# Channel-by-channel scratch layout and PSUM layout for the convolution of a hybrid decoder layer

### What is the reference?

```python
# x: (4, 4096, 1024) f32; one layer
xn = rms_norm(x, g_mix_norm)
q, k, v, u = split(xn @ w_in)                 # 512, 512, 512, 1024 columns
attn = moba_attention(rope(q), rope(k), v)    # 8 heads x 64; own block of 256 keys + top 3 past blocks
a, g = split(u + b_glu)                       # 512 channels each
h = a * sigmoid(g)
h = causal_depthwise_conv(h, w_dw, 31 taps) + b_dw
conv = swish(layer_norm(h))
x = x + concat(attn, conv) @ w_out
x = x + square(relu(rms_norm(x) @ w_mlp_in)) @ w_mlp_out
out = rms_norm(x, g_final)
```

### What was edited?

The scratch holds h as [channel tile, partition, chunk, channel, block, 9 groups], so that the 8 groups of a channel stand next to each other. GpSimd makes that order with two copies for each of 16 tiles ("hp"), between VectorE's transpose and the store; the transpose's input and output have one buffer each instead of two. The load back is one run of 4,608 bytes for each partition. PSUM holds the 64 results of a channel side by side. The two buffers of tap matrices are cleared as fp32.

```diff
-    h_s = nc.dram_tensor("h_scratch", [4, 128, 8, 8, 32], BF16).ap()
+    h_s = nc.dram_tensor("h_scratch", [4, 128, 4, 576], BF16).ap()
...
-        HT = cv.get([128, 2, 8, 9, 32], BF16)
+        HT = cv.get([128, 2, 4, 576], BF16)
+        HTc = HT.rearrange("p a h (c i s) -> p a h c i s", c=32, i=2)
...
-                    bv = bank[bank_of[item]].rearrange("p (i s c) -> p i s c", i=8, c=8)
+                    bv = bank[bank_of[item]].rearrange("p (k h i s) -> p k h i s", k=8, h=4, i=2)
...
-                        dst = bv[:, :, :, k]
-                        pe.matmul(dst, lhsT=BD[:, (u // 2) % 2, cl % 16, 0, :], rhs=HT[:, ct % 2, :, 1:9, cl], start=True, stop=False)
-                        ins = pe.matmul(dst, lhsT=BD[:, (u // 2) % 2, cl % 16, 1, :], rhs=HT[:, ct % 2, :, 0:8, cl], start=False, stop=True)
+                        dst = bv[:, k]
+                        pe.matmul(dst, lhsT=BD[:, (u // 2) % 2, cl % 16, 0, :], rhs=HTc[:, ct % 2, :, cl, :, 1:9], start=True, stop=False)
+                        ins = pe.matmul(dst, lhsT=BD[:, (u // 2) % 2, cl % 16, 1, :], rhs=HTc[:, ct % 2, :, cl, :, 0:8], start=False, stop=True)
...
-                    v_bz.on(dve.memset(BD[:, 0].rearrange("p c a t -> p (c a t)"), 0.0))
+                    v_bz.on(dve.memset(BDw[:, 0], 0.0))          # the same bytes as fp32; BD[:, 1] likewise
...
-                    v_hc.on(dve.tensor_copy(out=HT[:, ct % 2, :, 0, :], in_=hal[:, ct]))
+                    v_hc.on(dve.tensor_copy(out=HTc[:, ct % 2, :, :, :, 0].rearrange("p h c i -> p h i c"),
+                                            in_=hal[:, ct].rearrange("p (h i) c -> p h i c", h=4)))
...
-                    ... in0=bank[bank_of[item]].rearrange("p (b c) -> p b c", c=8),
+                    ... in0=bank[bank_of[item]].rearrange("p (c b) -> p b c", c=8),
...
-                    if n >= 2:
-                        dve.wait_ge(v_hT.h, n - 1)
-                    v_ev.on(dve.scalar_tensor_tensor(out=hTb[:, n % 2, :], ...))
+                    if n >= 1:
+                        dve.wait_ge(v_hT.h, n)
+                    v_ev.on(dve.scalar_tensor_tensor(out=hTb, ...))
                     wait_read(dve, item)
-                    if n >= 2:
-                        dve.wait_ge(d_ht[n % 2].h, 16 * (n // 2))
-                    v_hT.on(dve.transpose(out=hTt[:, n % 2, :], in_=hTb[:, n % 2, :]))
+                    if n >= 1:
+                        dve.wait_ge(p_hp.h, n)
+                    v_hT.on(dve.transpose(out=hTt, in_=hTb))
...
+                elif kind == "hp":
+                    n = item[1]
+                    own_done(p_hp)
+                    pool.wait_ge(v_hT.h, n + 1)
+                    if n >= 2:
+                        pool.wait_ge(d_ht[n % 2].h, 16 * (n // 2))
+                    for i in range(2):
+                        ins = pool.tensor_copy(out=hTs[:, n % 2, :, i, 1:9], in_=hTt[:, 256 * i:256 * i + 256].rearrange("p (s c) -> p c s", c=32))
+                    p_hp.on(ins)
...
-                    sp.wait_ge(v_hT.h, n + 1)
-                    d_ht[n % 2].on(sp.dma_start(out=h_s[ct, :, 2 * c:2 * c + 2], in_=hTt[:, n % 2, :]), 16)
+                    sp.wait_ge(p_hp.h, n + 1)
+                    d_ht[n % 2].on(sp.dma_start(out=h_s[ct, :, c], in_=hTp[:, n % 2, :]), 16)
...
-                    d_hl[ct % 2].on(sp.dma_start(out=HT[:, ct % 2, :, 1:9, :], in_=h_s[ct]), 16)
+                    d_hl[ct % 2].on(sp.dma_start(out=HT[:, ct % 2], in_=h_s[ct]), 16)
```

More of the change, by code:

```diff
@@ L104, in build_program @@
         rc = sb("rc", [128, 2, 16])
-        BIG_BYTES = 222016
+        BIG_BYTES = 222080
         BIG = sb("BIG", [128, BIG_BYTES // 2], BF16)
@@ L195, in build_program @@
         sg = cv.get([128, 512], F32)
-        hTb = cv.get([128, 2, 512], BF16)
-        hTt = cv.get([128, 2, 512], BF16)
+        hTb = cv.get([128, 512], BF16)
+        hTt = cv.get([128, 512], BF16)
+        hTp = cv.get([128, 2, 576], BF16)
+        hTs = hTp.rearrange("p a (c i s) -> p a c i s", c=32, i=2)
         xrow = [BIG[:, (off_VF + o) // 2:(off_VF + o) // 2 + 2048].bitcast(F32) for o in (4160, 8256, 20800, 24896, 12480, 29120)]
@@ L222, in build_program @@
         BD = cv.get([128, 2, 16, 2, 128], BF16)
+        BDw = BIG[:, off_F // 2: off_F // 2 + 8192].bitcast(F32).rearrange("p (a t) -> p a t", a=2)
         WO = BIG[:, off_F // 2: off_F // 2 + 8192].rearrange("p (k c) -> p k c", k=8)
@@ L262, in build_program @@
         d_cs = [sem("d_cs%d" % i) for i in range(2)]
-        p_const, p_vv, p_rs, p_vone, v_half = sem("p_const"), sem("p_vv"), sem("p_rs"), sem("p_vone"), sem("v_half")
+        p_const, p_vv, p_rs, p_vone, p_hp, v_half = sem("p_const"), sem("p_vv"), sem("p_rs"), sem("p_vone"), sem("p_hp"), sem("v_half")
         a_sq, a_wc, v_wc, v_xn, t_tr = sem("a_sq"), sem("a_wc"), sem("v_wc"), sem("v_xn"), sem("t_tr")
@@ L386, in stage_groups @@
                 if job[1] == "a":
+                    G[min(n + 1, len(jobs))].append(("hp", glu_no[job]))
                     G[min(n + 2, len(jobs))].append(("hw", glu_no[job]))
@@ L409, in build_program @@
             job_half(0, 1, "Q", 2), ("km", 0), ("cw", 3, 1), job_half(1, 1, "Q", 2), ("oh",), ("bw", 0), ("qr", 0), job_half(0, 1, "Q", 3),
-            job_half(1, 1, "Q", 3), ("cw", 4, 0), ("tr", 9), ("gate", 0), ("mx", 0, 0), ("sq", 10), ("hw", 0), ("hw", 1), ("br", 0),
+            job_half(1, 1, "Q", 3), ("cw", 4, 0), ("tr", 9), ("gate", 0), ("mx", 0, 0), ("sq", 10), ("br", 0),
             job_half(0, 1, "g", 0), ("mx", 0, 1), ("cw", 4, 1), job_half(1, 1, "g", 0), ("mx", 0, 2), job_half(0, 1, "a", 0),
-            ("sq", 11), ("mx", 0, 3), ("ldx", 12), ("sel", 0), ("sc", 10), job_half(1, 1, "a", 0), ("hw", 2), ("von", 0),
-            job_half(0, 1, "g", 1), ("ldx", 13), job_half(1, 1, "g", 1), job_half(0, 1, "a", 1), ("bt", 0), ("sc", 11), job_half(1, 1, "a", 1),
+            ("sq", 11), ("mx", 0, 3), ("ldx", 12), ("sel", 0), ("sc", 10), job_half(1, 1, "a", 0), ("hp", 0), ("von", 0),
+            job_half(0, 1, "g", 1), ("ldx", 13), job_half(1, 1, "g", 1), job_half(0, 1, "a", 1), ("bt", 0), ("sc", 11), ("hw", 0), job_half(1, 1, "a", 1), ("hp", 1),
             ("tr", 10), job_half(0, 1, "g", 2), job_half(1, 1, "g", 2), job_half(0, 1, "a", 2),
-            job_half(1, 1, "a", 2), ("tr", 11), job_half(0, 1, "g", 3), job_half(1, 1, "g", 3), job_half(0, 1, "a", 3),
-            job_half(1, 1, "a", 3), ("hw", 3), ("ldx", 14), ("cs", 3), ("ldx", 15), ("ldx", 16),
+            job_half(1, 1, "a", 2), ("hw", 1), ("hp", 2), ("tr", 11), job_half(0, 1, "g", 3), job_half(1, 1, "g", 3), job_half(0, 1, "a", 3),
+            job_half(1, 1, "a", 3), ("hp", 3), ("hw", 2), ("hw", 3), ("ldx", 14), ("cs", 3), ("ldx", 15), ("ldx", 16),
         ]))
@@ L1037, in piece @@
                     dve.wait_ge(t_proj.h, len(JOBS))
-                    v_bz.on(dve.memset(BD[:, 0].rearrange("p c a t -> p (c a t)"), 0.0))
-                    v_bz.on(dve.memset(BD[:, 1].rearrange("p c a t -> p (c a t)"), 0.0))
+                    v_bz.on(dve.memset(BDw[:, 0], 0.0))
+                    v_bz.on(dve.memset(BDw[:, 1], 0.0))
                 elif kind == "bd":
@@ L1067, in piece @@
                         dve.wait_ge(v_hal.h, 4)
-                    v_ev.on(dve.tensor_tensor(out=yv[:, ct, :, 8 * g8:8 * g8 + 8], in0=bank[bank_of[item]].rearrange("p (b c) -> p b c", c=8),
+                    v_ev.on(dve.tensor_tensor(out=yv[:, ct, :, 8 * g8:8 * g8 + 8], in0=bank[bank_of[item]].rearrange("p (c b) -> p b c", c=8),
                                               in1=bdw[:, 32 * ct + 8 * g8:32 * ct + 8 * g8 + 8].unsqueeze(1).to_broadcast([128, 64, 8]),
@@ L1165, in job_evac @@
                     dve.wait_ge(v_u.h, n + 1)
-                    if n >= 2:
-                        dve.wait_ge(v_hT.h, n - 1)
-                    v_ev.on(dve.scalar_tensor_tensor(out=hTb[:, n % 2, :], in0=b, scalar=b_a[:, idx:idx + 1], in1=sg, op0=ALU.add, op1=ALU.mult))
+                    if n >= 1:
+                        dve.wait_ge(v_hT.h, n)
+                    v_ev.on(dve.scalar_tensor_tensor(out=hTb, in0=b, scalar=b_a[:, idx:idx + 1], in1=sg, op0=ALU.add, op1=ALU.mult))
                     wait_read(dve, item)
-                    if n >= 2:
-                        dve.wait_ge(d_ht[n % 2].h, 16 * (n // 2))
-                    v_hT.on(dve.transpose(out=hTt[:, n % 2, :], in_=hTb[:, n % 2, :]))
+                    if n >= 1:
+                        dve.wait_ge(p_hp.h, n)
+                    v_hT.on(dve.transpose(out=hTt, in_=hTb))
                 elif jk == "h":
@@ L1177, in job_evac @@
                     dve.wait_ge(v_u.h, n + 1)
-                    if idx < 2:
-                        dve.wait_ge(v_hT.h, n - 1)
-                    else:
-                        dve.wait_ge(v_hal.h, idx - 1)
-                    h4 = hTb[:, n % 2, 0:256]
+                    if idx < 1:
+                        dve.wait_ge(v_hT.h, 16)
+                    else:
```

(3 more changed lines are left out.)

### What does the profiler show before the change?

The page is one execution under the profiler, slowest core; times in us unless marked ns, Lnnn a source line. Parts: engine busy times, 40 slices in busy tenths (PEclk is TensorE's granted clock), DMA queues, the critical chain, the costliest instruction groups (busy, mean ns, idle before and its releaser), DMA issues.

```text
span 1084.5 us, 17679 instructions; the slowest of 8 cores (1078.7 to 1084.5 us)
## 1 busy us (share of the span) xinstructions
PE 1025.4 (95%) x5362; PEld 494.2 (46%) x5362; DVE 613.9 (57%) x966; ACT 529.8 (49%) x705; POOL 142.4 (13%) x189
## 2 busy tenths in 40 slices
PE   3989999999999999999889999999999999999995
PEld 2444545454544454774334444444444444444442
DVE  2765455434431246677945656565656565656587
ACT  5544356576766768778983432222222222222143
POOL 1111033002300102531421210000000000000022
PEclk9989999999999999999999999999999999999997
DMA  8988254234412215523397933131313131312034
GB/s 269 308 233 242 86 136 123 85 98 113 127 50 55 64 35 128 143 67 116 100 275 183 217 92 113 35 117 40 117 39 117 40 117 39 117 40 78 1 136 175
DMA packets 74986, 126.42 MB, mean 117 GB/s; under 512 B 24048, under 2 KB 41072, under 8 KB 74352
## 3 DMA queue, kind: packets, MB, share of 16 engines
q1 hardware_dynamic: 57712, 121.05, 37.0%
q10 hardware_dynamic: 17184, 4.25, 2.4%
HBM read 103.65 MB, written 17.37 MB: 112 GB/s over the span
## 4 chain that ended last, share of the span: by engine, by line
PE 81%; DMA 5%; ACT 4%; DVE 4%; issue 4%; POOL 1%; ACTq 0%; SPq 0%; DVEq 0%; POOLq 0%
PE ps_JB L749 19%; PE ps_SA L768 19%; PE ps_SA L590 10%; PE ps_JB L651 10%; PE ps_OB L613 7%; PE ps_JB L646 4%; PE ps_SA L732 3%; ACT sb_BIG L867 2%; PE ps_JB L613 2%; DMA sb_BIG<-sb_BIG 2%; PE ps_SA L651 1%; DMA sb_BIG<-x_loc 1%; PE ps_TB L624 1%; DVE sb_BIG L1306 1%; PE ps_SA L646 1%
## 5 line engine op out<-in xcount | busy, mean ns | idle before, releaser
L867 ACT ACTIVATE sb_BIG<-ps_SA 128x1024 bf16<-128x1024 f32 (+1 forms) x288 | 278.3, 998 | 71.2 <-PE ps_SA L590 52.2
L768 PE MATMUL ps_SA<-sb_BIG 128*128 128x512 bf16 x1024 | 229.2, 381 | 3.7 <-DVE sb_BIG L1254 2.1
L749 PE MATMUL ps_JB<-sb_BIG 128*128 128x512 bf16 x1024 | 226.9, 379 | 1.0 <-ACT sb_BIG L912 1.0
L912 ACT ACTIVATE sb_BIG<-ps_JB 128x512 f32<-128x512 f32 x128 | 76.1, 596 | 293.0 <-PE ps_JB L749 289.5
L1306 DVE TENSOR_TENSOR sb_BIG<-ps_SA,sb_BIG 128x1024 f32<-128x1024 f32 x128 | 156.5, 1223 | 54.3 <-PE ps_SA L768 54.0
L590 PE MATMUL ps_SA<-sb_BIG 80*128 80x512 bf16 (+3 forms) x640 | 174.4, 353 | 12.7 <-ACT sb_BIG L867 11.0
L768 PEld LDWEIGHTS ps_SA<-sb_BIG 128*128 128x128 bf16 x1024 | 97.4, 98 | 129.9 <-issue 24.9
L749 PEld LDWEIGHTS ps_JB<-sb_BIG 128*128 128x128 bf16 x1024 | 100.0, 98 | 122.3 <-issue 1.9
L1254 DVE TENSOR_TENSOR sb_BIG<-sb_BIG 128x512 bf16<-128x512 f32 x128 | 88.3, 691 | 115.3 <-ACT sb_BIG L912 115.3
L613 PE MATMUL ps_OB<-sb_BIG 128*128 128x512 bf16 (+3 forms) x512 | 133.0, 350 | 3.5 <-DVE sb_BIG L1206 3.2
L651 PE MATMUL ps_JB<-sb_BIG 128*128 128x512 bf16 x544 | 133.7, 378 | 2.6 <-DVE sb_BIG L1168 2.6
(11 more groups left out here) (134 smaller groups left out, 944.6 us busy)
## 6 DMA issues: line engine op xcount, KB each, us to landing
sb_BIG<-w_m SPq DMA_DIRECT2D x32, 1024.0 KB, 5.9
sb_BIG<-x_loc SPq DMA_DIRECT2D x48, 512.0 KB, 6.1
sb_BIG<-w_in SPq DMA_DIRECT2D x10, 1024.0 KB, 14.2
y<-sb_BIG SPq DMA_DIRECT2D x15, 512.0 KB, 2.7
sb_BIG<-r_scratch SPq DMA_DIRECT2D x16, 256.0 KB, 4.4
sb_BIG<-k_scratch SPq DMA_DIRECT2D x8, 512.0 KB, 5.5
sb_BIG<-wtap SPq DMA_DIRECT2D x8, 512.0 KB, 5.1
sb_BIG<-w_out SPq DMA_DIRECT2D x8, 512.0 KB, 6.3
```

The costliest lines, as they stand in the source:

```text
L749: ins = pe.matmul(JB[ft % 2][:], lhsT=W1B[fb % 2][:, k, ft * 128:(ft + 1) * 128], rhs=HN[:, k, 512 * tc:512 * (tc + 1)], start=(k == 0), s ...
L768: ins = pe.matmul(SA[ti % 2][:, half * 512:(half + 1) * 512], lhsT=FF[:, ii % 2, ft, 128 * ti:128 * (ti + 1)], rhs=W2B[:, fb % 2, ft, half ...
L867: a_exp.on(act.activation(out=PTb[:, wi % 3, 0:w], in_=SA[wi % 2][:, 0:w], func=AF.Exp, scale=0.125))
L912: a_rl.on(act.activation(out=rl[:, ft % 2, :], in_=JB[ft % 2][:], func=AF.Relu))
```

### What were the times without the change?

| | before |
|---|---|
| time, median of 3 runs | 1087.35 us (1087.04 to 1088.05) |
| profiled execution, span of the slowest core | 1084.5 us (cores 1078.7 to 1084.5) |
| TensorE matmul busy | 1025.4 us, 95% |
| VectorE busy | 613.9 us, 57% |
| ScalarE busy | 529.8 us, 49% |
| GpSimd busy | 142.4 us, 13% |
| chain that ended last, by engine | PE 81%, DMA 5%, ACT 4%, DVE 4%, issue 4% |

### What was predicted before the run?

The prediction took TensorE to bound the convolution stage and ScalarE the slots past it. It summed 1087.35 - 10 (convolution) + 0.5 (single buffers) to about 1078 us, with a range of 1073 to 1084.5 us.

### Did it help?

The edit hardly moved the run time (-0.3%).

| | before | after |
|---|---|---|
| time, median | 1087.69 us (6 runs) | 1084.72 us (6 runs) |
| ratio to before, 95% interval | | 0.997 (0.9958 to 0.9982) |
| profiled span, slowest core | 1084.5 us (core 5) | 1084.3 us (core 3) |
| TensorE matmul busy | 1025.4 us | 1011.4 us |
| GpSimd busy | 142.4 us | 161.4 us |

The change made the kernel 3 us faster, 0.3%. It was run again later beside its own runs of the kernel before: 0.9971 (0.9951 to 0.999).

The account below looks back on a forecast made before the run.

Parts of the forecast that it names:

- TensorE bounds the convolution: Convolution stage, 425.5 to 494 us: TensorE busy 67.7 of 68.5 us, ScalarE 49.7 and VectorE 49.8.
- A stride is what makes the products slow: Convolution products: their 0.11 us spacing comes from strides of 64 bytes in h and 32 bytes in PSUM, both removed.
- 0.057 us for a product once the strides are gone: Convolution: at the gate products' spacing, 256 products need 14.6 us in place of 28.2, 13.6 us less for TensorE.
- 51 us in place of 61, a gain of 10: Convolution, 433 to 494 us: ScalarE and VectorE nearly full, so not all of TensorE's 13.6 us saving reaches the end.
- The single buffers may cost 0.5 us in all: GpSimd's copies of h: 1.6 us a tile, 16 times, while GpSimd is idle; waits cost perhaps 0.5 us in all.
- The forecast's picture of a slower kernel: Eight-element runs read slowly, products stay at 0.11 us, VectorE's transposes wait for GpSimd and hold TensorE's banks: about 1090 us; slower 0.07.

### Why was the prediction wrong: the convolution gained what was forecast, and late stores and the copies gave most of it back?

The forecast was 1078 us: 10 us gained in the convolution, 0.5 us lost to the new waits. Measured were 1084.7 us against 1087.7, a gain of 3 us, and just outside the range of 1073 to 1084.5. The main cause of the small gain is that the change makes the stores of h late: with the stores alone put back to their old place the kernel took 1080.6 us.

**TensorE bounds the convolution: right.** It was busy 67.7 of 68.5 us there. With cheaper products it fell to 61.0.

**A stride is what makes the products slow: right, but only one of the two named.** The forecast put the 0.11 us down to the 64 bytes between columns of h and the 32 bytes in PSUM together. With the PSUM layout changed alone the distance stayed at 0.11 us and the kernel did not get faster (ratio 1.0018, 1.0002 to 1.0034). With the order of h changed and PSUM strided it was 0.056 us, and with both 0.032. In these runs the slower of the two accesses sets the pace; they don't add. The Trainium skill, page "SBUF — State Buffer", section "Door 1: The DMA port swizzle", says that SBUF serves lines of 16 bytes, 8 bf16, so that each step to a new line costs, and that PSUM has lines of 8 bytes, where any pattern that isn't contiguous slows the products. The traces agree on h, 0.11 against 0.032 us, and on PSUM once h is packed, 0.056 against 0.032 us; while h was strided PSUM's stride cost nothing.

**0.057 us for a product once the strides are gone: too high.** It was taken from the gate's products, which have 128 columns; those of the convolution have 64 and take 0.032 us. So the gate's 0.057 us was not a floor of the weight load. It cost the forecast little, since the kernel with 0.056 us a product takes 54.1 us for the convolution and that with 0.032 us 52.7.

**51 us in place of 61, a gain of 10: right.** From the first to the last product the convolution took 62.3 us before and 52.7 us after, a gain of 9.6 us. Below 0.056 us a product no engine fills the stage alone, as forecast: TensorE 61.0, ScalarE 56.7 and VectorE 53.9 of 68.5 us. That the size came out so near is in part luck: the forecast had the products too dear and no fall of the clock, and the clock did fall here (told below), each 3.4 us of it going with about 1 us of the convolution.

**"The single buffers may cost 0.5 us in all": this step failed.** The convolution began 6.2 us later than before. The forecast counted the work of GpSimd's copies (1.6 us a tile, measured 1.2 to 1.6) and the time between tiles; it had no term for the landing of the stores, which the copies wait for, nor for what the copies do to the work around them. But the change also moves the stores of the first chunk behind the read back of the bias rows in SyncE's program, where SyncE stands still for some 6 us; the printed part of the diff leaves that move out. In core 0 the first store went out at 80.9 us instead of 73.5. Each copy needs the store before the last one, and each transpose the copy before it, so one late store stopped GpSimd for 9.5 us and VectorE for 7.0 us in core 0, and all that stands behind in VectorE's program with them; TensorE waited 4.5 us there. (Over the cores the copy waited 6.4 to 12.3 us and the transposes 2.2 to 8.6 us.) The forecast's picture of a slower kernel had VectorE's transposes wait for GpSimd and hold up TensorE, and that half of it came true. SyncE's own loads of x, behind the stores in its program, came late too, and how the loss divides between the two ways isn't shown.

With the stores put back where they were, and nothing else changed, the kernel took 1080.6 us (ratio 0.9948, 0.9932 to 0.9965), and was level with the kernel before at the 25th attention product (110 us), where the changed one is 3.9 us behind. So the main cause of the small gain is the place of the stores in SyncE's order: it gave back some 3 to 4 of the 9.6 us. The distance from the first attention product to the convolution says 4.1 us (348.8 to 344.7). On one chip the changed kernel with the results strided in PSUM took 1084.2 us and the one with the stores put back 1080.6, with ratios of 0.9978 and 0.9948 to the kernel before, so 3.3 to 3.6 us. The ratio of the changed kernel itself, 0.997 in two separate rounds, leaves some 2.4 us, and the intervals (0.9958 to 0.9982 with the stores moved, 0.9932 to 0.9965 with them put back) overlap a little, so the size is less sure than the place.

**The rest of the loss: GpSimd's copies run into VectorE's work.** Another 2.1 us are lost between the 41st and the 65th attention product (131 to 164 us), in the tiles of the second chunk. Of them 1.5 to 1.6 us stand in all eight cores of each of the five kernels with the copies, also with the stores put back and with a second transpose buffer, and none with the PSUM layout alone. The copy pushes GpSimd's multiplication of an attention result 1.5 us back, into the time in which VectorE scales an x tile. In the kernel with the old order and two buffers that scaling begins while the multiplication runs and takes 1.70 us instead of 0.73, and one behind it 1.02 us instead of 0.43; TensorE waits for both. With one transpose buffer 0.99 us of it is a wait of the transpose for the copy, and the sum is the same. So this is the price of where the copies stand in GpSimd's program; whether another place would avoid it wasn't tried. The rest, 0 to 1.6 us by core, comes between the 45th and the 49th product, where in core 1 TensorE waits 1.02 us for a load of K; what makes that load late stays open.

**The sum.** What was measured, 9.6 less 6.2, gives 3.4 us; the time fell by 3.0.

### What carries over to other kernels?

When a change puts an engine between a producer and a store, follow the buffer back from the store's landing to the producer, and read where the queue that issues the store stands still: here a store moved past a 6 us wait of that queue was 7.3 us late. Read also which work the new instructions push back on their engine, and what it then meets on the others. A product whose distance is far above that of others with the same weights may be held by its access pattern, and the layouts of its operand in SBUF and of its result in PSUM can be tried one at a time; here only the slower counted. Where one engine fills 99% of a stage and two others 73% of it, as here, not all that is taken off its work comes back: count the others first, as the 28.2 us of products that fell to 8.2 (256 at 0.11 and at 0.032 us) gave 9.6.

### What did the runs show of the hardware?

Products of 64 columns with their own 128x128 weights started every 0.032 us with h and PSUM packed, every 0.056 us with PSUM strided by 32 bytes, and every 0.11 us with h strided by 64 bytes, whatever PSUM's layout.

VectorE's scaling of an x tile took at most 0.76 us wherever no GpSimd instruction ran beside it. Begun while GpSimd's multiplication of two SBUF operands (64x512) was running, it took up to 1.8 us in the kernel with the old order and two transpose buffers, and up to 1.67 us before the change; begun ahead of that multiplication it took 0.74 to 0.76 us in both.

The granted clock fell inside the convolution. Before, it was 1.00 from 440 to 480 us in all eight cores; after, it was 0.87 to 0.96. Busy times of the changed kernel from 440 to 480 us, core 3:

```profile
440.00:480.00 40.00, 34.18 (x290) 17.82 (x287) 33.44 (x36) 30.26 (x32) 20.59 (x10) 0.87 0.58 146
```

and core 0:

```profile
440.00:480.00 40.00, 33.39 (x317) 18.06 (x315) 36.10 (x39) 32.46 (x35) 22.87 (x10) 0.96 0.55 146
```

A mean of 0.87 over 40 us is some 10 us at 1.2 GHz and the rest at 2.4. Over the eight cores the convolution took 52.3 to 52.7 us where the mean was 0.96 (some 3.4 us at 1.2 GHz), 53.4 and 53.6 us at 0.915, and 54.7 us at 0.87: about 1 us for each 3.4 us of the lower clock. That the fall causes them wasn't tried. The fall comes after the quick products, which begin at 432 to 437 us; that they bring it on isn't shown. With products 0.056 us apart three cores of eight kept 1.00 from 440 to 480 us, and with the PSUM layout alone, products still 0.11 us apart, one core had 0.50 from 432 to 440 us.

GpSimd's copies with a step of 64 bytes between the elements read take 0.61 us for 256 elements, 2.4 ns each. The clear of 8 KB a partition took 3.47 us as bf16 and 1.77 us as fp32. VectorE's copy of the halo, now to single elements 18 bytes apart, went from 0.32 to 0.74 us (medians of four), and its read of PSUM, with the channels side by side or 32 bytes apart, stayed at 0.69 us.
